# Which double of expert weights lies in the buffer that is filled once per layer

### Which function is being tuned?

```python
h2 = rmsnorm(x, norm2)
# top-1 of 4 expert groups, then top-2 of the 4 experts of that group
for e in range(N_EXPERTS):
    act = jax.nn.silu(xt @ w_gate[e]) * (xt @ w_up[e])
    out = out + combine[:, e:e + 1] * (act @ w_down[e])
return x + out
```

### What does the change do?

Double 3 instead of double 0 is put into the buffer that is filled once. Double 0 goes to the place that double 1 had (`raws[2:4]`), double 1 to the place that double 3 had (`wide[0:2]`), and double 2 stays in `s03`; so that the ring keeps its order, the places `s03` and `wide[0:2]` are exchanged in it. The places are filled in the same order as before. From double 9 on, each load waits for the double that lay in its place: doubles 9, 10 and 11 wait for doubles 0, 1 and 2 (before: 1, 2 and 3), double 12 and all later ones for the double eight before, as they did.

```diff
-SLOT_USES = [len(range(1 + j, DOUBLES, RING)) for j in range(RING)] + [1]
+HELD = 3
+
+
+def slot_of(d):
+    return d if d < HELD else ONCE if d == HELD else (d - 1) % RING
+
+
+SLOT_USES = [sum(slot_of(d) == j for d in range(DOUBLES)) for j in range(RING + 1)]
...
-        ring = [raws[:, 2:4, :].rearrange("p s n -> p (s n)"), s03[:, 24:24 + 2 * UCOL]]
-        ring += [wide[:, 2 * j:2 * j + 2, :].rearrange("p s n -> p (s n)") for j in range(3)]
+        halves = [wide[:, 2 * j:2 * j + 2, :].rearrange("p s n -> p (s n)") for j in range(3)]
+        ring = [raws[:, 2:4, :].rearrange("p s n -> p (s n)"), halves[0], s03[:, 24:24 + 2 * UCOL], halves[1], halves[2]]
         ring += [raws[:, 4:6, :].rearrange("p s n -> p (s n)"), vat[:, D:D + 2 * UCOL],
                  raws[:, 0:2, :].rearrange("p s n -> p (s n)"), lru_full32[:, :]]
...
             def load_double(flow, d, row):
-                j = (d - 1) % RING if d else ONCE
+                j = slot_of(d)
...
             def load_rest(flow, before, row, first):
 
                 for d in range(first, DOUBLES):
-                    if d:
-                        eng.wait_ge(flow.unit_used, before + 2 * (d + 1))
+                    if d != HELD:
+                        earlier = d - RING if d - RING > HELD else d - RING - 1
+                        eng.wait_ge(flow.unit_used, before + (AHEAD + 2 * (earlier + 1)))
                     load_double(flow, d, row)
...
                         eng.wait_ge(w_used, l * W_UNITS + (38 + SLOTS))
-                        load_first(l, 0)
+                        load_first(l, HELD)
                 eng.wait_ge(pv_done, l * 4 + 4)
                 load_first(l, 7)
-                for u, j in ((W_UNITS - 3, 1), (W_UNITS - 1, 8)):
+                for u, j in ((W_UNITS - 3, 0), (W_UNITS - 1, 8)):
...
-                    load_first(l, 3 + u % SLOTS)
+                    load_first(l, (1, 4, 5)[u % SLOTS])
...
-                    turn, slot = divmod(6 * i + j - 1, RING) if i or j else (0, ONCE)
+                    d = 6 * i + j
+                    slot = slot_of(d)
+                    turn = sum(slot_of(e) == slot for e in range(d))
```

### What did one profiled run look like?

How to read it: one execution, slowest core, us unless ns; L and a number is a source line. 1 busy time by engine, 2 the same in 40 slices (tenths; PEclk the granted TensorE clock), 3 DMA queues, 4 the chain that set the end, 5 groups by cost and what they waited for, 6 DMA issues and landing times.

```text
span 1064.9 us, 14225 instructions
## 1 busy us (share of the span) xinstructions
PE 1039.1 (98%) x6092; PEld 725.9 (68%) x6092; DVE 521.9 (49%) x735; ACT 399.5 (38%) x532; POOL 8.0 (1%) x24
## 2 busy tenths in 40 slices
PE   7999999999999999999999999999999999999996
PEld 7988889999883434343398888999998734343432
DVE  6859857756751111111187697587566511111112
ACT  5675446654421111111175744475543211111112
POOL 0000000000000000000000000000000000000000
PEclk9999999999999999999999999999999999999999
DMA  9444544345978999999955355333478899999994
GB/s 352 169 150 163 192 161 157 118 152 206 375 316 320 427 429 425 430 426 428 390 200 193 123 195 200 128 116 154 159 259 364 325 376 426 428 427 426 430 427 178
DMA packets 28871, 301.41 MB, mean 283 GB/s; under 512 B 3200, under 2 KB 3840, under 8 KB 4992
## 3 DMA queue, kind: packets, MB, share of 16 engines
q1 hardware_dynamic: 28080, 296.73, 69.5%
q10 hardware_dynamic: 720, 3.67, 0.9%
HBM read 299.34 MB, written 1.05 MB: 282 GB/s over the span
## 4 chain that ended last, share of the span: by engine, by line
PE 87%; DMA 6%; DVE 3%; issue 1%; ACT 1%; SPq 0%; DVEq 0%; POOL 0%; ACTq 0%; POOLq 0%
PE pS L1250 27%; PE pair L1129 8%; PE pair L1131 8%; PE pair L1130 8%; PE pair L1166 7%; PE pair L1167 7%; PE pair L1168 7%; DMA vat<-experts 3%; DMA wide<-experts 3%; PE pair L1178 2%; PE pS L1339 2%; PE pO L1189 2%; PE pS L1352 1%; PE pO L1426 1%; PE pO L1409 1%
## 5 line engine op out<-in xcount | busy, mean ns | idle before, releaser
L686 DVE TENSOR_TENSOR split<-raws,split 128x2048 fp32r<-128x2048 f32 x86 | 196.6, 2290 | 109.7 <-ACT split L372 109.6
L372 ACT ACTIVATE split<-raws 128x2048 fp32r<-128x2048 f32 x86 | 164.6, 1917 | 34.0 <-PE pair L1168 15.7
L1129 PE MATMUL pair<-split,act_h 128*128 128x512 f32 x352 | 141.0, 401 | 0.5 <-DVE act_l L969 0.5
L1166 PE MATMUL pair<-act_h,split 128*128 128x256 f32 x480 | 138.1, 288 | 0.0
L1131 PE MATMUL pair<-split,act_l 128*128 128x512 f32 x352 | 137.3, 390 | 0.0
L1130 PE MATMUL pair<-split,act_h 128*128 128x512 f32 x352 | 137.2, 390 | 0.0
L1167 PE MATMUL pair<-act_l,split 128*128 128x256 f32 x480 | 135.7, 283 | 0.0
L1168 PE MATMUL pair<-act_h,split 128*128 128x256 f32 x480 | 135.7, 283 | 0.0
L1250 PE MATMUL pS<-wide,s 128*64 128x512 f32 x576 | 128.9, 595 | 4.9 <-DMA wide<-experts 3.6
L1250 PE MATMUL pS<-raws,s 128*64 128x512 f32 x544 | 121.8, 595 | 0.0
L1250 PEld LDWEIGHTS pS<-wide,s 128*64 128x64 f32 x576 | 39.6, 137 | 81.5 <-issue 71.1
(11 more groups left out here) (224 smaller groups left out, 1417.2 us busy)
## 6 DMA issues: line engine op xcount, KB each, us to landing
raws<-stream SPq DMA_DIRECT2D x88, 1024.0 KB, 4.8
wide<-experts SPq DMA_DIRECT2D x36, 2048.0 KB, 18.7
raws<-experts SPq DMA_DIRECT2D x34, 2048.0 KB, 17.7
vat<-experts SPq DMA_DIRECT2D x12, 2048.0 KB, 20.0
s<-experts SPq DMA_DIRECT2D x12, 2048.0 KB, 17.1
lru_full<-experts SPq DMA_DIRECT2D x2, 2048.0 KB, 8.2
vat<-blockdiag ACTq DMA_DIRECT2D x2, 1024.0 KB, 8.0
vat<-norm_rows ACTq DMA_DIRECT2D x3, 512.0 KB, 8.9
```

The source lines that it names most:

```text
L372: nc.scalar.activation(high[:, s, :], raws[:, s, :], ACT.Copy).then_inc(high_ready, 1)
L686: nc.vector.tensor_tensor(low[:, s, :], raws[:, s, :], high[:, s, :].bitcast(f32), ALU.subtract).then_inc(low_ready, 1)
L1129: mm(outs[t], xh(k0 + k, t), high[:, slot, w], start=start and k == 0, stop=False)
L1166: mm(o, high[:, slot, w], xh[:, k, :], start=k == 0, stop=False)
```

### How fast was the old version?

| | |
|---|---|
| median of 3 runs | 1067.06 us (1066.98 to 1068.11) |
| profiled execution, its own time | 1067.03 us |
| span of its profile | 1064.9 us |
| TensorE (PE) busy | 1039.1 us, 98% |
| DMA queue of the weights (q1) | 296.73 MB, 69.5% of 16 engines' span |
| rate while the experts run, slices of 26.6 us | 425 to 430 GB/s |
| L1250, a TensorE matmul on expert weights | 595 ns mean, two at a time in halves of the array |

### Did it help?

The edit hardly moved the run time (-0.19%).

| | before | after |
|---|---|---|
| median | 1067.09 us (20 runs) | 1065.42 us (20 runs) |
| ratio | 1 | 0.9981, 95% interval 0.9975 to 0.9988 |
| profiled execution, its span | 1067.03 us, 1064.9 us | 1066.39 us, 1064.6 us |
| experts of the first layer, first to last L1250 (after: L1260) | 207.55 us | 205.87 us |
| experts of the second layer | 207.80 us | 207.83 us |

The account below looks back on a forecast made before the run. TensorE was taken to set the pace almost everywhere, with weight transfers falling behind it. From 1067.1 us, 1.3 to 2.0 us a layer, 2.6 to 4.0 in all, likeliest 3.2, gave 1063.9 us, between 1062.9 and 1065.8.

Parts of the forecast that it names:

- within 0.2%: Whole kernel: the case that the time changes by no more than 0.2% either way, chance 0.18.
- The sum of the forecast: Experts of both layers: waits shrink by 1.3 to 2.0 us a layer, 2.6 to 4.0 us in all, likeliest 3.2.
- The weights come 3.5 us earlier at first: Start of the experts: the first refill begins about 1 us after 325.9 instead of after 329.4, 3.5 us earlier.
- A second idle stretch ahead of double 12: Double 12 still waits for double 4, beginning near 343.7 instead of 346.1 us; a lead of 1.3 to 2.4 us stays.
- TensorE's late weights are worth 4.0 us in all: End of each layer's experts: five waits for weights, 4.0 us over both layers, are all the change can win.
- The first doubles are not held up by their new places: Start of the experts: all places but s03 are filled before s03's transfer ends at 325.5; double 1 is wanted at 325.9.
- the rival at 1073 us: Double 1, in a place filled late, holds TensorE up 4.5 us in each layer, about 1073 us; slower had chance 0.02.
- each layer's waits shrink by 1.3 to 2.0 us: End of each layer's experts: the lead kept by the transfers cuts about 2 us of waits by 1.3 to 2.0 us.
- the term of the second layer: Second layer's experts: their share of the forecast gain, 1.3 to 2.0 us less waiting for weights.

### Why was the prediction right in its direction and too large in its size?

The time of 1065.42 us lies in the forecast range of 1062.9 to 1065.8 us and on the forecast side, but the likeliest gain was given as 3.2 us and 1.7 us came. That is 0.16% by the medians and 0.19% by the ratio, inside "within 0.2%", which had a chance of 0.18 against 0.80 for more. The sum of the forecast, 2.6 to 4.0 us of gain, would have ended at 1064.5 us at the latest; the time is in the range only because the range was drawn wider than the sum, and that part is luck. The main cause of what was measured: the first refill of each layer no longer waits for double 1, so the weights start over 3 us earlier; in the first layer TensorE's late weights shrink by it, and the experts take 1.7 us less, while in the second the load of the final norm's row takes the gain away. With the places changed but the old release times the kernel took 1067.63 us beside 1067.54 us for the kernel before; the release alone makes the gain.

- The weights come 3.5 us earlier at first: right. In the first layer the first part of double 9 landed 10.6 us after the experts' start and not 14.1 us; in the second it was 11.0 and not 14.1 us.
- A second idle stretch ahead of double 12 eats most of it, and 1.3 to 2.4 us stay: right, at the low end. Double 12's first part came 1.5 us earlier in the first layer. The sum that was given yields only the 2.4; it left out, after the second stretch, the slow start of 1 us that it counted after the first, and with it comes to 1.4 us. With double 4 instead of double 3 held back, so that double 12 waits for double 3, it came 3.6 us earlier, and the kernel took 1062.83 us.
- TensorE's late weights are worth 4.0 us in all: too small. With only half of each refill loaded, so that no weight is late, the experts took 205.23 us in each layer, 4.9 us less in all than before. The list of waits shows less than the late weights cost: in the second layer of the kernel before double 47 was started 0.04 us after its landing, and no wait is shown ahead of it.
- The first doubles are not held up by their new places: right, no wait stands there, and the rival at 1073 us did not come about.
- The step that failed: each layer's waits shrink by 1.3 to 2.0 us. The first layer's experts did (207.55 to 205.87 us, and 205.75 us in a second trace). The second layer's did not (207.80 to 207.83 us, and 208.26 us in the second trace). The forecast read the idle stretch of the first layer and took the second for its copy. In the second layer the final norm's row, 0.5 MB from ScalarE's queue, is transferred at that very place. Before the change it ended in the idle stretch and cost nothing that can be measured: without it the kernel before took 1067.47 us beside 1067.69 us. After the change it runs beside the first refill: without it the changed kernel took 1063.82 us beside 1067.54 us for the kernel before, 1.5 us (by the ratios) to 2.0 us (by the medians) less than with it (1065.42 beside 1067.09 us), and its second layer's experts took 205.97 us. So the term of the second layer, 1.3 to 2.0 us, measured 0.

The Trainium skill, in DMA: Bandwidth & Descriptors, section "Issuing engines are not separate DMA queues", says that transfers started from ScalarE and from SyncE end up on the same 16 DMA engines and interleave. The trace agrees: from 846 to 854 us the row's queue took 16.2% and the weights' queue 78.3% of the same sixteen engines.

What TensorE meets is the last of the sixteen parts in which a double lands. In the second layer of the changed kernel double 45 landed at 190.5 us on average, 1.0 us earlier than before, but its last part at 193.1 us, as before. TensorE started that double 0.04 us after the last part and 2.6 us after the mean. The Trainium skill, again in DMA: Bandwidth & Descriptors, section "Why a DMA increments its semaphore by 16 and not by 1", says that the engines of one transfer finish independently and that only the full count means that the data has landed. The trace agrees: the sixteen landings of that double spread over about 4 us, and TensorE waited for the last.

Open: why the row, 1.2 us of the queue's time at 427 GB/s, goes with a mean only 0.2 to 0.5 us later and a last part about 2 us later; and why it does not each time. With double 4 held back the row ran beside the first refill too, yet the last part of double 45 came at 190.3 us in the second layer and 190.4 us in the first. No run here separates the parts.

### What carries over to other kernels?

When a prefetching queue is idle at one place of each pass, look in every pass at what else uses the idle stretch before counting it as won: a small load that was free there can begin to cost when the stretch closes. Follow the earlier start to the next buffer that is released late; here holding double 4 back instead of double 3 brought the gain from 1.7 to 4.7 us (medians; ratios 0.9981 and 0.9955 to the kernel before). And judge lateness by the last part of a transfer, not by the rate of the queue.

### What did the runs show of the hardware that was not expected?

- The sixteen parts of a transfer drift apart while the queue is saturated: 0.8 us between first and last at double 12 and 2.1 us at double 45 in the first layer before, 2.5 and about 4 us in the second layer after.
- Loads of instructions fit part of the drift. Most come as single packets of 16 KB on a queue of their own (q8); in the saturated stretches one took 0.9 to 1.1 us, and the weight packet that starts at its end 1.07 to 1.16 us, against 0.61 us for the median weight packet. In the first layer before, from 30 us after the experts' start to 10 us before their end, ten weight packets took over 0.7 us, and each of them starts within 0.02 us of the end of a load of instructions. No run leaves these loads out.
- The start of the kernel adds chance: of the 20 executions after the change, those with a mean granted clock of 0.998 of full speed took 1063.12 to 1065.26 us, those with 0.994 took 1065.52 to 1067.03 us. The profiled execution was one of the latter; its clock from 10 to 20 us was 0.66, and 1.00 in the second trace of the same kernel (0.998).
